# A decoder layer on one core: twelve loads of late vectors move from ACT's program to SP's, at its fifth weight transfer

**Profile.** How to read it: one execution, slowest core, us unless ns; L and a number is a source line. 1 busy time by engine, 2 the same in 40 slices (tenths; PEclk the granted TensorE clock), 3 DMA queues, 4 the chain that set the end, 5 groups by cost and what they waited for, 6 DMA issues and landing times.

```text
span 1259.0 us, 31631 instructions
## 1 busy us (share of the span) xinstructions
PE 986.8 (78%) x13385; PEld 605.3 (48%) x13386; DVE 157.1 (12%) x356; ACT 166.8 (13%) x433; POOL 97.6 (8%) x311
## 2 busy tenths in 40 slices
PE   3249999987979686855777789997779968689964
PEld 1147787744645353433444445554445544345532
DVE  0001401244101010100000001110101100011102
ACT  2011512031101010100010101110101110101101
POOL 0000000001111010100010101110101110101100
PEclk9569999985989898988898989998989998999988
DMA  8933558578999999999999997999999999999997
GB/s 317 364 144 134 218 224 351 208 289 350 407 408 409 410 409 410 410 409 409 410 410 409 410 410 306 411 409 410 410 409 410 410 410 409 410 410 410 409 410 290
DMA packets 120334, 461.46 MB, mean 367 GB/s; under 512 B 4141, under 2 KB 6998, under 8 KB 120054
## 3 DMA queue, kind: packets, MB, share of 16 engines
q1 hardware_dynamic: 114784, 456.14, 91.4%
q10 hardware_dynamic: 5526, 4.97, 1.3%
HBM read 458.48 MB, written 2.62 MB: 366 GB/s over the span
## 4 chain that ended last, share of the span: by engine, by line
SPq 52%; PE 27%; DMA 11%; ACTq 4%; issue 3%; DVE 1%; ACT 1%; POOL 0%; POOLq 0%; DVEq 0%
SPq L332 26%; SPq L340 16%; DMA weight_slots<-w_mlp 10%; PE banks L1297 9%; PE banks L1078 7%; SPq L338 6%; PE banks L1197 2%; PE banks L1209 2%; ACTq L484 2%; DMA weight_slots<-parked 2%; SPq L311 1%; PE banks L1041 1%; PE banks L1117 1%; SPq L370 1%; PE banks L1290 1%
## 5 line engine op out<-in xcount | busy, mean ns | idle before, releaser
L1297 PE MATMUL banks<-weight_slots,work_sb 128*32 128x256 f32 x9408 | 580.4, 399 | 33.7 <-ACT work_sb L697 27.4
L1297 PEld LDWEIGHTS banks<-weight_slots,work_sb 128*32 128x32 f32 x9408 | 323.2, 116 | 267.1 <-issue 43.6
L1290 PE MATMUL banks<-b1q,bsel 128*32 128x256 f32 x784 | 70.4, 433 | 152.5 <-DMA weight_slots<-w_mlp 145.4
L1078 PE MATMUL banks<-weight_slots 128*128 128x256 f32 x400 | 90.0, 387 | 38.0 <-DVE weight_slots L760 38.0
L1290 PEld LDWEIGHTS banks<-b1q,bsel 128*32 128x32 f32 x784 | 22.4, 115 | 182.7 <-DMA weight_slots<-w_mlp 105.0
L1078 PEld LDWEIGHTS banks<-weight_slots 128*128 128x128 f32 x400 | 77.2, 194 | 50.6 <-issue 40.0
L451 POOL TENSOR_TENSOR gsel<-sel,gates 128x128 f32<-128x128 f32 x98 | 37.0, 399 | 769.5 <-PE banks L1324 769.2
L985 DVE TENSOR_SCALAR work_sb<-banks 128x256 f32<-128x256 f32 x49 | 20.8, 424 | 570.6 <-PE banks L1297 570.6
L689 ACT ACTIVATE work_sb<-work_sb 128x256 f32<-128x256 f32 x49 | 20.4, 416 | 329.9 <-DVE work_sb L985 329.9
L678 ACT COPY work_sb<-banks 128x256 f32<-128x256 f32 x50 | 18.6, 372 | 314.5 <-PE banks L1283 314.5
L1276 PE MATMUL banks<-work_sb,gm 32*128 32x256 f32 x800 | 57.3, 400 | 0.6 <-ACT work_sb L700 0.6
(11 more groups left out here) (189 smaller groups left out, 467.5 us busy)
## 6 DMA issues: line engine op xcount, KB each, us to landing
weight_slots<-w_mlp SPq DMA_DIRECT2D x64, 4096.0 KB, 27.9
weight_slots<-w_mlp SPq DMA_DIRECT2D x64, 2048.0 KB, 29.0
weight_slots<-w_mod SPq DMA_DIRECT2D x4, 4096.0 KB, 17.3
weight_slots<-w_mod SPq DMA_DIRECT2D x4, 2048.0 KB, 18.9
weight_slots<-w_in SPq DMA_DIRECT2D x2, 4096.0 KB, 23.8
weight_slots<-w_in SPq DMA_DIRECT2D x2, 2048.0 KB, 32.5
weight_slots<-w_out SPq DMA_DIRECT2D x1, 4096.0 KB, 20.9
weight_slots<-w_in SPq DMA_DIRECT2D x1, 3072.0 KB, 16.9
```

What stands on the lines that cost most here:

```text
L1078: last = mm(b[:, 0:SEQ], w[:, k, cols], hT[:, k, :], start=(k == 0), stop=(k == KT - 1))
L1290: mm(bank[part[q], :], bsel[:, bias_row + q // 2, :], b1q[:, (q % 2) * QW:(q % 2 + 1) * QW], start=True, stop=False)
L1297: last = mm(bank[part[q], :], turned[:, at:at + BLK], w[:, k, cols[q]], start=(bias_row is None and k == 0), stop=(k == KT - 1))
```

**Starting point.**

| | value |
|---|---|
| time, median of three runs | 1262.68 us |
| span of the profiled execution | 1259.0 us |
| PE busy | 986.8 us, 78% |
| ACT busy | 166.8 us, 13% |
| bytes moved, mean rate | 461.46 MB, 367 GB/s |
| queue of SP's weights, queue of ACT's vectors | 456.14 MB, 4.97 MB |
| ACT has issued its eighth late load (`attn_sinks`) | 34.5 us |
| ACT issues the twelve loads that the diff moves | 34.5 to 77.8 us |
| DMA rate 40 to 70 us, 80 to 110 us | 338 to 398 GB/s, 13 GB/s |
| PE starts on the third `w_in` piece | 143.6 us |
| first expert weights issued | 212.5 us |

**Computes.**

```python
mod = (silu(c) @ w_mod + b_mod)                      # w_mod: 1024 x 6144, 24 MB
shift1, scale1, gate1, shift2, scale2, gate2 = jnp.split(mod, 6, axis=-1)
h = rmsnorm(x, g_pre_mix) * (1.0 + scale1) + shift1
z = h @ w_in + b_in                                  # w_in: 1024 x 3840, 15 MB
q, k, v, u_sg, v_sg, g_att, g_sg = jnp.split(z, SPLIT_POINTS, axis=-1)
y_att = sliding_window_attention(q, k, v, attn_sinks)
y_sg = chunked_spatial_gating(gelu(u_sg), gelu(v_sg), sg_ln_g, sg_ln_b, sg_w, sg_b)
merged = sigmoid(g_att) * (y_att @ w_br_attn) + sigmoid(g_sg) * (y_sg @ w_br_sg)
x = x + gate1 * rmsnorm(merged @ w_out + b_out, g_post_mix)
h = rmsnorm(x, g_pre_ffn) * (1.0 + scale2) + shift2
y = moe_ffn(h, w_router, b_router, w_mlp1, b_mlp1, w_mlp2, b_mlp2)   # 32 x 12 MB
x = x + gate2 * rmsnorm(y, g_post_ffn)
```

**Modification.** Twelve loads leave ACT's program and stand in SP's, ahead of the wait for its sixth piece (n == 5), right behind the issue of the fifth: two of the spatial bias, four of the late modulation bias, three of norm weights, the router's weights and two of the experts' biases. Their destinations and shapes stay. The semaphores are divided anew: `cols_in` counts the eight loads that stay, `late_in` nine of the moved ones, and a new one, `route_in`, the last three, for which PE waits ahead of the router.

```diff
--- before.py
+++ after.py
@@ -229,6 +229,7 @@
         root_in, root_out = sem("root_in"), sem("root_out")
         mod_full, mod_ready = sem("mod_full"), sem("mod_ready")
         mod_evac, modT_full, late_in = sem("mod_evac"), sem("modT_full"), sem("late_in")
+        route_in = sem("route_in")
         hT_dve, hT_act = sem("hT_dve"), sem("hT_act")
         z_full, z_evac = sem("z_full"), sem("z_evac")
         scores_full, logits_ready, probs_exp, probs_ready = map(sem, (
@@ -294,8 +295,33 @@
         @block.sync
         def _(sp):
 
+            def spread_vector(dst, src, done):
+
+                sp.dma_start(dst, src.rearrange("(q n) -> q n", n=QW).unsqueeze(1).to_broadcast(
+                    [NQ, QUARTER, QW])).then_inc(done, 16)
+
+            def load_late_vectors():
+
+                for half in range(2):
+                    sp.dma_start(sg_bias[half * HD:(half + 1) * HD],
+                                 t["sg_b"].rearrange("l (j h) t -> (l h) j t", h=2)[half:half + 1]
+                                 .to_broadcast([HD, 4, P])).then_inc(late_in, 16)
+                for i in range(4):
+                    spread_vector(mod_late[:, i // 2, (i % 2) * QW:(i % 2 + 1) * QW],
+                                  t["b_mod"][0, D * (i + 2):D * (i + 3)], late_in)
+                spread_vector(post_rows[:, 0, 0:QW], t["g_post_mix"][0], late_in)
+                spread_vector(post_rows[:, 1, 0:QW], t["g_pre_ffn"][0], late_in)
+                spread_vector(post_rows[:, 1, QW:2 * QW], t["g_post_ffn"][0], late_in)
+                sp.dma_start(wr, t["w_router"][0].rearrange("(k p) e -> p k e", p=P)
+                             ).then_inc(route_in, 16)
+                sp.dma_start(b2_sb, t["b_mlp2"][0]).then_inc(route_in, 16)
+                sp.dma_start(b1q[:], t["b_mlp1"].rearrange("l e (n c) -> (l e n) c", c=HALF)
+                             ).then_inc(route_in, 16)
+
             for n in range(FRONT_PIECES):
                 s = n % FRONT_SLOTS
+                if n == MOD_LATE[0] + 1:
+                    load_late_vectors()
                 if n >= FRONT_SLOTS:
                     sp.wait_ge(*piece_done[n - FRONT_SLOTS])
                 if n == 0:
@@ -528,22 +554,6 @@
                              (bias_router, t["b_router"]), (turn_rank, t["rank_of_turn"]),
                              (sink8, t["attn_sinks"])):
                 act.dma_start(dst, src.to_broadcast([P, src.shape[1]])).then_inc(cols_in, 16)
-            for half in range(2):
-                act.dma_start(sg_bias[half * HD:(half + 1) * HD],
-                              t["sg_b"].rearrange("l (j h) t -> (l h) j t", h=2)[half:half + 1]
-                              .to_broadcast([HD, 4, P])).then_inc(cols_in, 16)
-            act.dma_start(wr, t["w_router"][0].rearrange("(k p) e -> p k e", p=P)
-                          ).then_inc(cols_in, 16)
-            act.dma_start(b2_sb, t["b_mlp2"][0]).then_inc(cols_in, 16)
-            act.dma_start(b1q[:], t["b_mlp1"].rearrange("l e (n c) -> (l e n) c", c=HALF)
-                          ).then_inc(cols_in, 16)
-            for i in range(4):
-                spread_vector(mod_late[:, i // 2, (i % 2) * QW:(i % 2 + 1) * QW],
-                              b_mod[D * (i + 2):D * (i + 3)], late_in)
-            spread_vector(post_rows[:, 0, 0:QW], t["g_post_mix"][0], late_in)
-            spread_vector(post_rows[:, 1, 0:QW], t["g_pre_ffn"][0], late_in)
-            spread_vector(post_rows[:, 1, QW:2 * QW], t["g_post_ffn"][0], late_in)
-
 
             act.wait_ge(modT_full, 1)
             for i in range(2):
@@ -759,7 +769,7 @@
             for k in (0, 1, 4, 5):
                 v.tensor_scalar(hT[:, k, :], bigf[:, k * SEQ:(k + 1) * SEQ], A1[:, k:k + 1],
                                 modT[:, k:k + 1], ALU.mult, ALU.add).then_inc(hT_dve, 1)
-            dve.wait_ge(cols_in, 16 * 13)
+            dve.wait_ge(cols_in, 16 * 8)
             link(v.tensor_scalar(sink8, sink8, 8.0, None, ALU.mult))
 
             dve.wait_ge(z_evac, 9)
@@ -817,7 +827,7 @@
             probs(1, L0, P)
 
 
-            dve.wait_ge(late_in, 16 * 7)
+            dve.wait_ge(late_in, 16 * 9)
             dve.wait_ge(mod_full, 4)
             link(v.tensor_tensor(mod_late[:, 0, :], mod_late[:, 0, :], mod_ps, ALU.add))
             dve.sem_inc(mod_evac, 1)
@@ -1211,6 +1221,7 @@
                     last.then_inc(y_full, 1)
 
 
+            pe.wait_ge(route_in, 16 * 3)
             for m in range(TT):
                 for h in range(2):
                     pe.wait_ge(h2_ready, 2 * m + h + 1)
```

**Outcome.** Run time went down by 3.1%.

The kernel takes 1222.75 us, the median of four runs (1222.43 to 1225.5), against 1262.29 us before (1261.1 to 1262.98). The ratio is 0.9693, with a 95% interval of 0.9679 to 0.9707: 39.5 us or 3.1% faster. The profiled execution has a span of 1221.2 us (before 1259.0).

What follows compares the result with a forecast made beforehand. The prediction took the kernel to be bound here by ACT's program, not by work. PE's start comes 36 us earlier and everything behind moves with it: 1262.7 - 36 = 1226.7, predicted as 1227 us, range 1222 to 1236.

Steps and rivals of the forecast that it cites:

- ACT free at 39.4 us: On ACT without the twelve loads: free from 34.5 us, modulation copy at about 39.4 instead of 77.87 us.
- What bounds PE's start next: At PE's input projection: first half of the first w_in piece lands at 42.9 us; PE starts near 43, 36 us earlier.
- The delay moved to SP is hidden: On SP's queue: sixth weight piece issued 5 us late, at 78, landing at 92, needed at 108; 16 us slack.
- The strongest rival: On SP: twelve loads hold it until about 135 us, PE 41 us late to sixth piece, 1268 us; slower: chance 0.02.
- The rest moves along: Behind PE's start: the front is a chain on PE, so all through the experts' weight stream moves 36 us earlier.
- The clock's term: On PE: a slow clock, named beside slower issuing on SP, may cost a few us of the gain.

**Why the prediction was right: ACT's program stood in front of PE.**

**The cause.** The gain is the time in which ACT was issuing vector loads while PE waited for a copy (of the turned modulation, out of PSUM) that stood behind them in ACT's program. PE's start on the input projection moved from 79.03 to 42.26 us, 36.8 of the 39.5 us. With all twelve loads put back on ACT and the new semaphores kept, the kernel took 1265.8 us (before 1261.3 on that chip). With them on ACT but behind that copy and the modulated input, PE started at 44.0 us, ran into a wait of 26.8 us for ACT's next eviction, and the time was 1255.7 us. With only three of them back ahead of the copy (the router's weights and the experts' two biases), they held ACT for 10.6 us, PE started 3.4 us later than after the change, and the time was 1228.6 us. So the cause is what ACT issues ahead of work that PE needs. The new semaphores bring nothing. The vectors' traffic on ACT's queue does slow weights in flight (the fourth and fifth pieces took 33.6 and 37.0 us to land before, 30.4 and 34.0 after), but PE waited for neither piece.

**ACT free at 39.4 us.** Forecast: ACT's copy at about 39.4 instead of 77.87 us. It came at 39.53.

**What bounds PE's start next.** Forecast: the first half of the first `w_in` piece, landing at 42.9, so PE near 43. Its landing time fell from 30.1 to 29.3 us, and PE started at 42.26 with the wait ended by that transfer. This is also why 38.3 us of ACT's time were worth 36.8 and not more.

**The delay moved to SP is hidden.** Forecast: SP through with the twelve loads at about 78 us, the sixth weight piece (4 MB) issued 5 us late, landing at 92, needed at 108. Measured: through at 80.8, issued at 80.9, landed at 96.2, needed at 104.6. The slack was 8.4 us instead of 16, half of what was forecast, but enough: SP was 3 us later, the landing took 15.3 us and not 13.9, and PE came 3.4 us sooner. The delay was mis-sized as well. Before, SP issued the sixth piece at 109.31, right behind the start of matmuls at 109.21; after, these start at 70.20, so the loads held the piece back by some 10.6 us and not 5. The fifth piece had landed by 72.1 us, sooner than the 76 us of the forecast, but five more loads kept SP until 80.8. With the loads one piece later the sixth piece was issued at 72.95, and the time did not fall, 1225.0 against 1222.75 us with overlapping runs. The loads are not cheap on SP either (34.6 us of issuing, against 43.3 on ACT); SP had until about 70 us nothing else to do. The strongest rival, that the loads would hold SP until about 135 us and give 1268 us, did not come true.

**The rest moves along.** Forecast: everything behind PE's start moves with it, up to the experts' weights. They were first issued at 173.44 instead of 212.45 us, and the last reload of parked rows, on which the end of the kernel waits, starts 39.2 us earlier.

**The term that was missing.** The sum was a gain of 36 us and the result 39.5: the time, 1222.75 us, is inside the range of 1222 to 1236 but 4 us under the forecast of 1227 and close to the lower end. 0.8 us is PE's start, at 42.26 and not at 43. The larger term, 2.2 us, is TensorE's clock, which the forecast had only as a cost that might come. Before, PE idled for 37.97 us with the granted clock at 0.50 (1.2 GHz), where it had been since 34 us. It was still 0.50 when PE started, and was back at 1.00 (2.4 GHz) by 84 us; the first eighty matmuls took 19.77 us. After, it was 1.00 from 42 us on, and they took 17.53. Before, in stretches of 2 us (us, us, PE, PEld, DVE, ACT, POOL busy, granted clock, DMA share, GB/s):

```profile
80.00:82.00 2.00, 2.00 (x6) 1.63 (x5) 0.31 (x2) 1.29 (x3) 0.64 (x1) 0.50 0.27 92
82.00:84.00 2.00, 2.00 (x7) 1.59 (x7) 0.00 (x0) 0.00 (x0) 0.45 (x1) 0.59 0.27 88
84.00:86.00 2.00, 2.00 (x11) 1.77 (x10) 0.00 (x0) 0.47 (x1) 0.00 (x0) 1.00 0.04 12
```

The two terms bring the sum to 39.0 us, which is also what the traces show up to the experts' weights; the last 0.5 us is within the spread of the runs. The clock's term is in part luck: in the kernel with the loads one piece later, which does the same up to 46.3 us, the clock fell at 44 us in the profiled execution and the first eighty matmuls took 19.22 us.

The Trainium skill, in "DMA: Bandwidth & Descriptors", section "Issuing engines are not separate DMA queues", says that transfers issued by different engines share the same 16 DMA engines, and that issuing from several of them only saves the issuing time, "which is usually small relative to the DMA itself". The first half agrees with this case: the vectors on ACT's queue made the fourth and fifth weight pieces on SP's queue land some 3 us later. The second doesn't hold here: while the weights kept the DMA engines full, four of the loads of 128 KB took 6.4 to 9.9 us of ACT's time each (the trace of before, 41.8 to 73.0 us). The one that took 9.94 us to issue landed 20.4 us after its issue began, so issuing was about half of it, and such issuing is what PE waited for.

**What to carry to other kernels.**

An engine that both computes and issues transfers executes them in one order: a load that nobody needs soon can hold up a small copy that everybody waits for. Where the chain of waits names an engine's queue, or a first instruction after a long idle time that was ended by "issue", look at what that engine issues just before, and move it behind the work that others need, or to an engine that has nothing to do then. Before moving it, work out from the trace when the new engine's next transfer is issued, when it lands and when it is needed; and count with what bounds the waiting engine next, here the weights' landing at 42 us.

**What the runs showed of the hardware.**

**The price of issuing a load depends on what is already under way.** The same load of the expert biases (32 rows, 128 KB) held ACT for 9.94 us in the kernel before, while the DMA engines moved 341 GB/s (41.8 to 51.8 us), and for 9.03 us with three loads back on ACT (376 GB/s). With all twelve back on ACT and this load near their end, when the rate was down to 110 GB/s (77 to 83 us), it took 3.85 us. The three loads of norm weights took 7.42, 7.37 and 4.14 us on ACT from 58.2 to 77.2 us in that same kernel, and 1.11, 1.35 and 1.25 us on SP from 71.8 us on, when the rate was 90 GB/s. SP's own 4 MB pieces show it too: in the kernel before, one took 9.70 us to issue at 29.3 us and one 0.37 us at 109.3 us. The rate alone does not set the price. Right behind the 9.94 us of the experts' biases a load of 256 KB took 0.45 us. With the twelve loads behind ACT's copy, the first three (128 KB each) took 0.69, 0.62 and 0.58 us at 372 GB/s (40 to 42.5 us), and the next three 16.47 us together. So a few loads seem to find room and the next ones wait; no run separates the number of loads under way from the rate. With the same twelve on ACT in another order PE started 5.05 us later, which may be for this reason. On SP right behind a weight piece, the two loads of the spatial bias took 13.92 us while earlier weights were still landing (404 GB/s), and 1.51 us when they were issued at 73.4 us (68 GB/s).

**Whether TensorE slows down in the first tiles varies.** Two kernels that do the same up to 46.3 us, the one after the change and the one with the twelve loads on SP a piece later, in stretches of 2 us (columns as above). After the change:

```profile
44.00:46.00 2.00, 2.00 (x11) 1.77 (x10) 0.00 (x0) 0.00 (x0) 0.12 (x1) 1.00 1.05 383
46.00:48.00 2.00, 2.00 (x11) 1.74 (x11) 0.00 (x0) 0.47 (x1) 0.00 (x0) 1.00 1.07 395
```

With the loads a piece later:

```profile
44.00:46.00 2.00, 2.00 (x8) 1.64 (x7) 0.00 (x0) 0.00 (x0) 0.00 (x0) 0.65 1.05 389
46.00:48.00 2.00, 2.00 (x6) 1.60 (x5) 0.00 (x0) 0.00 (x0) 0.00 (x0) 0.50 1.05 383
```

PE had idled for 1.63 us ahead of its start in the first and for 2.63 us in the second; the second fell to 0.50 (1.2 GHz) and was back at 1.00 from 48 us on. Meanwhile it did 6 matmuls in 2 us instead of 11, and it needed 19.22 instead of 17.53 us for its first eighty. Four runs of each kernel spread over 3.1 and 3.4 us, which such a stretch would account for in good part; only one execution of each was profiled, so that stays a reading. The Trainium skill, in "TensorE: Matmul & The Clock Gate", section "Part 1: The HAM clock gate (the "warmup" mystery)", says that how many matmuls run on the slow clock differs from run to run of one kernel. These two traces are of two kernels and not of one, but fit that: the slow stretch began before anything in which the two differ.
